# Projection units in pieces of six matmuls instead of three, and new orders for five engine queues

**Profiler page.** One profiled execution on the slowest core, in us unless ns is written; L12 is line 12 of the kernel. 1 busy time (PEld: TensorE's weight loads), 2 busy tenths in 40 slices (PEclk: granted clock), 3 DMA queues, 4 the chain that ended last, 5 costly groups with the idle time before them and its releaser, 6 DMA issues.

```text
span 696.8 us, 17753 instructions; the slowest of 8 cores (687.6 to 696.8 us)
## 1 busy us (share of the span) xinstructions
PE 666.9 (96%) x6873; PEld 477.5 (69%) x6873; DVE 458.2 (66%) x1140; ACT 329.5 (47%) x775; POOL 218.9 (31%) x473
## 2 busy tenths in 40 slices
PE   5989999999999998999999999999999999999893
PEld 3957944655676667867856677767796776898461
DVE  4899564889576634878366656787625766377754
ACT  5685343356447443583145433764214654554531
POOL 1440020656346125512511135442802621001011
PEclk9998899999999998999999999999999999999997
DMA  8754211243112103320021212201011231134002
GB/s 239 227 152 147 63 28 50 90 93 94 34 35 60 30 16 91 85 84 19 19 51 46 86 52 77 68 27 51 13 22 62 67 85 36 31 124 136 1 4 88
DMA packets 44355, 48.45 MB, mean 70 GB/s; under 512 B 27953, under 2 KB 31985, under 8 KB 44146
## 3 DMA queue, kind: packets, MB, share of 16 engines
q1 hardware_dynamic: 43840, 47.21, 24.1%
q10 hardware_dynamic: 434, 0.13, 0.1%
HBM read 40.21 MB, written 7.11 MB: 68 GB/s over the span
## 4 chain that ended last, share of the span: by engine, by line
PE 84%; DVE 5%; issue 2%; ACT 2%; DMA 1%; POOL 0%; SPq 0%; POOLq 0%; ACTq 0%; DVEq 0%
PE bank L818 50%; PE bank L1034 3%; PE bank L1059 3%; PE bank L1008 3%; PE bank L1090 2%; PE bank L959 2%; PE bank L979 2%; PE bank L1017 2%; PE bank L982 2%; PE bank L992 2%; PE bank L913 2%; PE bank L1046 2%; PE bank L924 2%; PE bank L831 2%; PE bank L963 1%
## 5 line engine op out<-in xcount | busy, mean ns | idle before, releaser
L818 PE MATMUL bank<-xTh,W 128*128 128x512 f16 (+3 forms) x944 | 282.9, 358 | 4.2 <-DVE xTl L1465 2.6
L818 PE MATMUL bank<-xTl,W 128*128 128x512 f16 (+3 forms) x472 | 167.6, 357 | 0.0
L818 PEld LDWEIGHTS bank<-xTh,W 128*128 128x128 f16 x944 | 92.6, 99 | 81.4 <-DVE xTl L1465 3.0
L818 PE MATMUL bank<-W,xTh 128*128 128x128 f16 x1280 | 114.7, 222 | 0.0
L818 PE MATMUL bank<-W,xTl 128*128 128x128 f16 x640 | 111.9, 221 | 0.0
L818 PEld LDWEIGHTS bank<-W,xTh 128*128 128x128 f16 x1280 | 101.2, 99 | 2.2 <-issue 0.8
L818 PEld LDWEIGHTS bank<-xTl,W 128*128 128x128 f16 x472 | 46.9, 99 | 27.5 <-issue 0.3
L818 PEld LDWEIGHTS bank<-W,xTl 128*128 128x128 f16 x640 | 63.5, 99 | 0.0
L1365 DVE SCALAR_TENSOR_TENSOR W<-wst,W 128x512 f16<-128x512 f32 x60 | 43.6, 755 | 26.0 <-ACT W L1097 26.0
L1782 POOL TENSOR_TENSOR A<-A,masks 128x512 f32<-128x512 f32 x16 | 21.1, 1324 | 95.0 <-DMA A<-g_scr 94.5
L1652 DVE CUSTOM_DVE_ANT_0 SC<-bank,keys 128x512 f32<-128x512 f32 (+2 forms) x64 | 38.8, 638 | 15.5 <-PE bank L1034 15.0
(11 more groups left out here) (222 smaller groups left out, 1313.3 us busy)
## 6 DMA issues: line engine op xcount, KB each, us to landing
wst<-in_w SPq DMA_DIRECT2D x30, 512.0 KB, 3.7
SC<-in_x SPq DMA_DIRECT2D x16, 512.0 KB, 5.6
A<-g_scr SPq DMA_DIRECT2D x16, 256.0 KB, 3.3
a_scr<-A SPq DMA_DIRECT2D x16, 256.0 KB, 2.0
wst<-in_w_out SPq DMA_DIRECT2D x4, 512.0 KB, 3.8
Cv<-in_w_out SPq DMA_DIRECT2D x4, 512.0 KB, 4.3
keys<-in_c_keys SPq DMA_DIRECT2D x1, 1024.0 KB, 10.0
A<-a_scr SPq DMA_DIRECT2D x64, 8.0 KB
```

The lines of the kernel that those rows point to most:

```text
L818: mm = pe.matmul(dst, lhs, rhs, start=start, stop=stop)
```

**Timings so far.**

| | before |
|---|---|
| median of 3 runs | 699.56 us |
| the profiled execution: time, span of its slowest core | 698.83 us, 696.8 us |
| spans of its 8 cores | 687.6 to 696.8 us |
| granted TensorE clock, slowest core and the others | 0.976, 0.984 to 0.989 |
| TensorE matmuls busy | 666.9 us (96%) |
| VectorE, ScalarE, GpSimd busy | 458.2, 329.5, 218.9 us |
| share of TensorE in the chain of work that ended last | 84% |

**Task.**

```python
h = rmsnorm(x, norm_w)                       # x: 2048 x 1024
proj = h @ w_in                              # 4104 columns
gq, gk, gv, gz, gb, ga, dq, dk, dvv, dz = split(proj)
# group A, 4 heads x 128: gated delta rule in chunks
qkv = silu(causal_depthwise_conv([gq, gk, gv], conv_w)); gq, gk = l2norm(gq), l2norm(gk)
m = strict_lower((k * beta) @ k.T * decay);  t_inv = inverse(I + m)
for each chunk:  v_new = u - w @ state       # a chain over the sequence
                 o     = q_dec @ state + a_qk @ v_new
                 state = state * exp(g_last) + k_dec.T @ v_new
o_a = rmsnorm(o, gdn_norm_w) * silu(gz)
# group B, 4 heads: causal softmax attention, two maps subtracted, ALiBi
o_b = rmsnorm((softmax(s0) - lam * softmax(s1)) @ dv) * silu(dz)
return rmsnorm(x + concat(o_a, o_b) @ w_out, final_norm_w)
```

**Patch.** The pieces of a projection unit become twice as large, 6 wide matmuls or 12 or 24 narrow ones where there were 3, 6 or 12. The lists of all five queues are set anew, with the same steps. Two projection units that are computed row tile by row tile at the start keep their four pieces. The banks in which units land follow from the order. Nothing of the arithmetic changes.

```diff
-PIECES = {"conv": 8, "dk": 8, "dv": 8, "z": 4, "q": 4, "dq": 4}
+PIECES = {"conv": 4, "dk": 4, "dv": 4, "z": 2, "q": 2, "dq": 2}
...
     "tensor": """
-        xb conv ba xb*2 dv conv*2 xb dv*2 conv ba*3 xb*2 dv conv*5 xb ba conv*3 xb*2 kq*4 xb kq*4 conv*3 xb conv*3
-        xb conv xb conv dv xb dv*2 ba*2 xb ba*3 xb ba*6 dv*7 gate dv gate dv*13 gram conv*32 kq*9 tv gram kq*10 tv
...
-        kq*7 gram s1 kq pt gq kq s2 kq s3 tv pt y kq s1 z2 kq*2 s2 kq*2 s3 kq pt s1 kq*2 s2 kq*2 s3 kq*2 s1 y kq s2
-        kq z2 s3 kq y kq s1 z2 tk conv*6 gram conv*2 s2 pt tv s3 z1*2 pv y s1 z1 z2 s2 z1 y s3 conv*2 z2 s1 conv y
...
-        pv s1 z0 sc s2 z2 s3 z0 ot z0*2 gq ot s1 y sc s2 sc s3 o sc s1 tk z2 o s2 oq ot s3 s1 s2 s3 ot pt s1 pt s2 o
-        s3 pt o s1 pt ot s2 s3 pv o*2 ot o*2
+        xb*2 conv xb ba conv*2 xb dv*3 ba conv ba xb*2 dv conv*3 xb conv xb kq*4 xb ba*4 xb*2 dv ba dv xb*2 ba*3 dv
+        ba xb ba xb dv ba xb dv ba dv ba dv*6 gate conv gate conv*7 gram kq*3 tv kq conv*12 kq gram kq*5 tv kq gram
...
+        pt kq y kq*2 z2 kq tk kq*5 gram s2 pt kq s3 kq s1 pt z0 s2 z0 pv dv*2 s3 dv s1 dv s2 dv s3 y s1 tv z2 s2 dv
+        s3 dv*2 s1 y conv s2 z2 s3 conv y s1 conv z2 s2 conv s3 conv*2 s1 gram s2 tk tv s3 dv*2 y s1 dv s2 z2 s3 dv
+        y dv z2 dv y s1 dv s2 z2 s3 dv s1 z1 s2 z1 s3 tk s1 sc*4 conv*3 s2 conv s2 s3 y tv s3 z2 s1 gq y s2 oq z2
...
+        s1 y s3 dv s1 dv s2 dv s3 z2 dv s1 y dv s2 z2 s3 dv s1 y dv*2 s2 conv s3 conv s1 pv s2 z2 s3 gq sc s1 oq z0 sc
+        s2 tk z0 s3 ot*2 s1 sc s2 sc s3 o s1 ot s2 ot o s3 o pt*2 o pt s1 pt s2 ot s3 pv o*2 ot o*2
     """,
     "scalar": """
...
     "vector": """
...
     "gpsimd": """
...
     "sync": """
...
```

More of the change, by code:

```diff
@@ L161 @@
     "tensor": """
-        xb conv ba xb*2 dv conv*2 xb dv*2 conv ba*3 xb*2 dv conv*5 xb ba conv*3 xb*2 kq*4 xb kq*4 conv*3 xb conv*3
-        xb conv xb conv dv xb dv*2 ba*2 xb ba*3 xb ba*6 dv*7 gate dv gate dv*13 gram conv*32 kq*9 tv gram kq*10 tv
-        kq*5 conv*12 kq*4 z0*2 gram sc z0*2 tv conv*2 sc conv*2 sc conv*2 sc conv*2 gram z1*4 conv*2 y conv*3 z2
-        conv*2 y conv*2 z2 conv pt*2 conv y conv*3 tk conv pt conv pt conv*3 tv z2 conv y conv*2 s2 conv s3 conv*2
-        s1 z2 s2 gram s3 conv*4 s1 conv*2 s2 y conv s3 z2 conv*3 s1 y conv s2 tk tv s3 conv*4 s1 conv*2 gram conv pv
@@ L167 @@
-        z2 oq conv sc s2 y conv s3 z2 s1 sc y conv sc z2 conv sc y conv s2 kq*2 s3 kq*2 s1 tk kq s2 kq z2 kq*4 s3
-        kq*7 gram s1 kq pt gq kq s2 kq s3 tv pt y kq s1 z2 kq*2 s2 kq*2 s3 kq pt s1 kq*2 s2 kq*2 s3 kq*2 s1 y kq s2
-        kq z2 s3 kq y kq s1 z2 tk conv*6 gram conv*2 s2 pt tv s3 z1*2 pv y s1 z1 z2 s2 z1 y s3 conv*2 z2 s1 conv y
-        s2 conv s3 z2 sc s1 sc z0*3 s2 sc s3 z0 dv s1 tk dv s2 dv*3 s2 s3 tv sc s3 dv y dv*2 z2 conv*7 s1 y conv oq
-        s2 z2 conv*2 y conv*2 tk conv s3 pt conv s1 conv gram s2 conv pt conv s3 conv pt conv*6 dv*7 s1 pt dv s2
@@ L172 @@
[L172 to L181, removed]
@@ L182 @@
-        s1 kq*2 s2 y kq s3 z2 kq s1 y kq tv kq s2 z2 sc kq*2 y kq z2 tk kq y kq s3 kq tk s1 z2 kq s2 dv*3 sc s3 dv*4
-        s1 dv*2 s2 dv*2 s3 dv*10 s1 pt*2 s2 dv*2 pt*2 y s3 dv*2 s1 z2 dv*2 s2 dv*3 s3 y dv*2 s1 conv*2 s2 conv*2 s3
-        pv s1 z0 sc s2 z2 s3 z0 ot z0*2 gq ot s1 y sc s2 sc s3 o sc s1 tk z2 o s2 oq ot s3 s1 s2 s3 ot pt s1 pt s2 o
-        s3 pt o s1 pt ot s2 s3 pv o*2 ot o*2
+        xb*2 conv xb ba conv*2 xb dv*3 ba conv ba xb*2 dv conv*3 xb conv xb kq*4 xb ba*4 xb*2 dv ba dv xb*2 ba*3 dv
@@ new lines @@
+        ba xb ba xb dv ba xb dv ba dv ba dv*6 gate conv gate conv*7 gram kq*3 tv kq conv*12 kq gram kq*5 tv kq gram
+        kq conv*6 z0*2 kq*2 gram z1 sc tv z1 conv sc tv conv sc conv sc conv y conv*2 z2 conv*2 y conv z2 conv*2 y
+        conv tk conv*3 pt*2 gram conv pt conv*2 z2 conv s2 conv pt y s3 conv*3 s1 pv s2 z2 s3 sc s1 y sc z2 s2 sc s3
+        y conv tk s1 sc kq*2 s2 gq tv z2 s3 oq y s1 z1 s2 z2 gram s3 z1 conv s1 conv*2 y conv z2 conv*4 kq pt kq*4
+        pt kq y kq*2 z2 kq tk kq*5 gram s2 pt kq s3 kq s1 pt z0 s2 z0 pv dv*2 s3 dv s1 dv s2 dv s3 y s1 tv z2 s2 dv
@@ new lines @@
+        s3 dv*2 s1 y conv s2 z2 s3 conv y s1 conv z2 s2 conv s3 conv*2 s1 gram s2 tk tv s3 dv*2 y s1 dv s2 z2 s3 dv
+        y dv z2 dv y s1 dv s2 z2 s3 dv s1 z1 s2 z1 s3 tk s1 sc*4 conv*3 s2 conv s2 s3 y tv s3 z2 s1 gq y s2 oq z2
+        gram s3 conv*4 y s1 pt*2 s2 z2 s3 tk conv*4 gram conv s1 pt*2 conv*2 pv s2 conv sc y sc conv sc tv conv sc
+        z2 conv y s3 conv z2 kq y kq conv*2 s1 conv s2 conv s3 pt conv*4 s1 kq s2 tk gram s3 kq*3 s1 kq s2 kq s3
+        kq*5 s1 kq s2 kq s3 tv kq pt*2 z2 s1 y kq s2 kq s3 z2 pt conv y conv pv z0*2 z2 sc*2 s1 conv s2 sc s3 y conv
@@ new lines @@
+        z2 s1 conv s2 conv s3 tk sc s1 gram dv s2 dv s3 tv dv y s1 dv s2 dv s3 dv s1 pt z2 s2 dv s3 dv s1 dv s2 y s3
+        z2 s1 pt*2 y dv*3 s2 z2 tv conv s2 tk s3 y conv s3 z2 s1 conv s2 y s3 pt z2 s1 conv s2 y conv s3 z2 conv*3
+        oq s1 conv s2 gq gram s3 tk conv*2 tv y conv z2 gram s1 conv*3 s2 conv s3 y s1 conv z2 s2 conv s3 y s1 conv
+        s2 tk z2 s3 conv s1 conv s2 conv s3 conv s1 tv conv s2 dv y s3 dv gram s1 z2 dv*2 s2 y conv z2 conv y s3 pv
+        z2 sc tk s1 conv s2 sc conv sc gram sc z1 s3 z1 kq s1 kq s2 kq tv y kq*2 s3 kq s1 kq z2 s2 kq y s3 kq s1 z2
@@ L186 @@
+        s2 kq s3 kq s1 pt*2 s2 y s3 pt z2 tk s1 pt s2 kq tv s3 s2 y pv s3 z2 s1 sc y s2 sc s3 z2 kq s1 y s2 kq s3 z2
+        s1 kq sc s2 tk kq s3 y s1 kq z2 kq s2 dv s3 sc y s1 dv*4 s2 z2 s3 dv s1 y s2 pt tk s3 z2 dv s1 pt*2 s2 dv pt
+        y s3 dv s1 dv s2 dv s3 z2 dv s1 y dv s2 z2 s3 dv s1 y dv*2 s2 conv s3 conv s1 pv s2 z2 s3 gq sc s1 oq z0 sc
+        s2 tk z0 s3 ot*2 s1 sc s2 sc s3 o s1 ot s2 ot o s3 o pt*2 o pt s1 pt s2 ot s3 pv o*2 ot o*2
     """,
     "scalar": """
-        xq w xq xb xq w xq xb*2 w xq w xb xq*3 conv xq convb xq xb dv xb xq xb xq conv xb*2 xq xb xq convb kq xq xb
@@ L189 @@
[L189 to L202, removed]
+        xq w xq*2 xb*2 w xq xb w xq w xb xq*3 conv xq xb convb dv xq xb*2 conv xq xb xq*2 convb xq kq xb*2 xq xb*2
@@ new lines @@
+        xq xb*3 dv xb gate dv gate dv gate*4 conv e2 convb gbm*2 conv gbm*2 tv convb kq conv convb conv convb conv w
+        kq w convb tv kq w conv w conv convb z0 convb kq w tv z1 tv w conv ex y w ex convb prg conv prg y prg*2 w
+        convb full y conv tk convb gbm pt*2 conv pt convb s2 conv pt y pv s2 y s2 full y conv tk ex s2 kq ex oq y
+        prg*2 e2 s2 prg*2 convb tv z1 gbm y convb conv w full conv w pt kq pt w y kq tk w gbm kq s2 pt w pt kq s2 z0
+        pv dv s2 y tv s2 convb*2 dv y s2 full w y conv s2 gbm w conv s2 tk tv y s2 dv y full y s2 dv s1 w s2 z1 tk
@@ new lines @@
+        gbm s3 s1 ex s2 ex s2 convb y prg*4 convb y s2 oq conv tv s3 e2 full convb y pt s2 pt conv tk gbm convb conv
+        pt*2 convb pv s2 conv y tv ex y ex conv prg y prg*3 convb full convb kq gbm s2 conv pt w conv w s2 tk kq w
+        s2 kq w kq s2 tv pt*2 convb y s2 w kq pt y convb conv w pv z0 full w s2 y s2 conv tk gbm ex s2 ex tv prg y
+        prg*2 dv s2 prg pt s2 dv s1 s2 y s3 full pt*2 y convb s1 dv s2 tv convb tk y s2 s3 gbm s2 y pt full conv s2
+        y convb gbm conv oq s2 convb tk tv y conv e2 convb s2 conv y s2 full convb y s2 tk conv s2 convb tv conv s2
@@ L203 @@
+        y gbm convb w dv s2 y full y w pv tk gbm s2 conv w ex z1 ex kq prg y tv convb s2 prg w prg*2 kq s2 w y s2
+        full kq s1 pt s2 pt y pt s3 tk pt s2 s1 tv s2 s3 y pv y s2 full y s2 kq s2 tk y kq s2 y ex*2 dv prg s2 prg*2
+        full prg y s2 pt tk pt s2 pt wo pt wo dv y s2 wo*2 dv y wo s2 wo full y wo s2 dv wo conv convb s2 pv oq s2
+        tk z0 ot*2 s2 ex*2 s2 ot s1 prg*4 ot s3 pt*3 s1 pt s2 ot s3 pv ot
     """,
     "vector": """
-        xa w_low*2 xb xa*2 w_low*2 xb*2 xa w_low*4 xb xa*2 tap*4 xa convb xa xb dv xb xa xb tap xa tap xb tap xa tap
@@ L206 @@
[L206 to L225, removed]
@@ L226 @@
-        ofin on o s1 pt ot s3 ofin pv o pvf o on ot o*2
+        w_low xa w_low xa xb xa xb w_low xb xa w_low*5 xb xa*2 tap*4 xb convb dv xa*2 xb xa tap xa tap*3 xb convb xa
+        kq xb*2 xa*2 xb*2 xa*2 xb*2 xa xb*2 dv xb gate*2 dv gate dv gate*4 tap*4 convb gram grama tap*4 convb kq
+        tap*4 convb tap*4 convb tap*2 w_low*2 gram grama tap*2 kq w_low*2 convb gram kq w_low*2 grama tap*3 w_low
+        tap w_low convb tap z0 tap*3 convb kq gram w_low*2 sc z1 grama sc*2 w_low*2 sc tap*4 w_low z2 w_low pr convb
@@ new lines @@
+        prg tap*4 w_low z2 w_low convb prg*3 tap*4 convb pt gram tap*4 z2 grama pt*2 convb pt s3 s1 pv z2 s3 sc s1
+        sc z2 sc s3 pvf s1 sc gq kq s3 z2 tap s1 pr tap*3 z2 gram s3 tap*2 grama s1 tap*2 convb z1 prg convb z2
+        w_low*2 prg*3 w_low pt w_low kq pt w_low*2 kq z2 w_low*2 kq gram pt s3 grama s1 w_low pt kq w_low z0 pv pvf
+        s3 s1 dv s3 tap*2 s1 tap*4 convb tap s3 tap z2 convb s1 dv z2 s3 s1 w_low*2 z2 s3 s1 w_low gram grama s3
```

(31 more changed lines are left out.)

**After the run.** Slower: a run takes 1.6% more time than it did.

| | before | after |
|---|---|---|
| median | 697.95 us (4 runs, 694.94 to 701.39) | 710.15 us (4 runs, 706.74 to 710.91) |
| ratio to before, 95% interval | | 1.0164, 1.0102 to 1.0226 |
| the profiled execution, span of its slowest core | 698.83 us, 696.8 us | 706.74 us, 704.7 us |
| spans of the 8 cores, their mean | 687.6 to 696.8, 690.1 us | 696.4 to 704.7, 700.8 us |
| TensorE matmuls busy | 666.9 us | 667.5 us |

A forecast was written before the change was run, and what follows sets the result against it. The prediction took TensorE to bound the kernel: 699.6 us, less 4 for borders between steps and 1 for the tail, gave 694.6 us. It predicted 695 us, 684 to 706 us for 8 in 10.

The forecast's parts named there:

- That TensorE bounds the kernel and the matmuls stay: TensorE busy without a gap from 150 to 250 and 450 to 550 us; no matmul removed or added.
- A quarter of the borders between small and large steps would go, worth 4 us: TensorE, 96 y and z2 steps: two borders each at 0.09 us, 17 us at most; a quarter taken as removed.
- 1 us less in the tail, from the same steps in another order: Last 57 us, TensorE idle for 13: same steps behind the last projection in slightly different order, 1 us less.
- The way to a slower kernel, recurrence steps waited for in order, 714 us: Waits of 0.48 us at 31 of 188 recurrence steps add 15 us; slower by over 1% had chance 0.18.
- The range: Whole kernel: 684 to 706 us for 8 in 10, around 695 us.
- the chance of 0.18 for slower: Whole kernel: 0.18 for slower by over 1%, beside 0.40 for faster by over 1% and 0.42 for within 1%.

The follow-up runs named there:

- the version with ten places mended: The changed kernel, pieces of six kept, with step order changed at ten places, the turn from head 0 to head 1 included; 1.0152 of the kernel before.
- the one with an eleventh: The ten-place version, with ScalarE also copying two recurrence results before two score-row exponentials at the turn of heads; 1.0087 of the kernel before.

**Why the prediction missed.**

The kernel was forecast at 695 us, 684 to 706, and took 710.15 us for 697.95. The main cause of the loss is that TensorE, which bounds the kernel, waits 10 us more, at single places where one engine's in-order list stands wrong against another's: TensorE comes to a step whose bank or operand isn't ready yet. An account of all distances between matmul starts has 21.8 us of such waits before and 31.8 us after, of 10.7 us more of mean core span. Shown by experiment is this for six places: in a version of the changed kernel with the large pieces kept, steps were moved by one to five places in the lists. Three of the waits were for ScalarE or VectorE, which had the needed step behind something else; at the other three TensorE's own list came to a step too early. This version runs at 1.000 (0.9965 to 1.0034) of the kernel before. Against the two profiles of the changed kernel its mean core span is 9.6 us shorter (692.1 for 701.7), of which 5.8 are waits and 3.6 the half clock that follows long waits. The other places, under 1 us each but for a few, weren't followed back one by one.

- **That TensorE bounds the kernel and the matmuls stay** held: 6,873 matmuls in both, 666.9 and 667.5 us busy. What doesn't follow from it is that the lists of the engines with spare time can be left out. VectorE is busy for 66% of the span and ScalarE for 47%, and their order made the longest new waits: at the probability transpose with 2.5 us of wait ScalarE stood idle for 2.6 us ahead of an exponential with the two copies behind it that TensorE needed. The forecast looked at TensorE's list alone.
- **A quarter of the borders between small and large steps would go, worth 4 us.** This step failed outright. The borders are as many after as before, 192: each of the 96 small steps still stands alone, as the next level's step has to wait for the one before it. And the sign of the neighbourhood was wrong: a recurrence step behind a small step doesn't save, it costs, since its two records then stand 0.213 us apart for 0.109 behind a wide matmul. 60 recurrence steps stand behind a small or a score step for 43 before, which is 1.8 us, and some 40 behind narrow f16 matmuls for 21 (0.165 us apart), which is 1.1 us. In place of minus 4 us the term is plus 3.0, as TensorE's work went from 647.4 to 650.4 us.
- **1 us less in the tail, from the same steps in another order.** The sign held, the premise didn't: the new list has 31 steps behind the last projection piece for 41, with 10 recurrence steps for 15. From the last recurrence step to the end it is about 1 us less (21.3 and 20.1 us), and behind the last projection piece the recurrence's waits alone fell by 3.2 us. So the term was too small, and most of what the kernel lost it lost ahead of this part.
- **The way to a slower kernel, recurrence steps waited for in order, 714 us.** The time was near by luck. The mechanism is there, but it is a small part: ahead of the last projection piece, where the pieces between the steps went, 11 recurrence steps of each core waited for 3 before, 3.3 us for 0.7 in all, and not 31 steps for 15 us. In the tail they waited less, so that in sum the recurrence went from 4.2 to 3.6 us. The waits grew at scores (0.5 to 4.3 us), probability transposes (0.3 to 2.5), levels of the inverse (1.2 to 2.8), inputs and projections (11.1 to 12.5) and outputs (3.8 to 4.6). Most of the loss is at the steps around the recurrence.
- **The range**, up to 706 us, was worked out as if only TensorE's own list could go wrong, and the chance of 0.18 for slower with it. Five new lists with 2,163 steps are five ways to stand wrong.

Two other explanations fell as the whole cause. With pieces of three put back into the new order, some of them moved past a short step, it took 1.0269 (1.02 to 1.0338) of the time before, and mended with pieces of six it took 1.000; so the size of the pieces alone isn't what makes the changed kernel slow. It isn't free either: joined in the old order and nothing else changed the large pieces took 1.0127 (1.008 to 1.0174), with 4.3 us of new waits at the recurrence ahead of the last projection piece, and the changed kernel has 2.6 us of that kind. A slow inverse isn't the whole: with most of GpSimd's part of it left out the mean core span fell by 3.3 us of the 10.7 in one run.

Still open: the mended version still has 5.0 us more waits than the kernel before and 3.0 us more work. It is level with it in time, and 2.0 us longer in mean core span, as it loses 5.8 us less to the clock; how much of that low loss of clock is luck isn't known; the ratio itself is of ten runs. In it the waits of the recurrence are 4.1 us above the kernel before ahead of the last projection piece and 3.2 us below it behind that piece; whether smaller pieces would give these 4.1 back in the mended order wasn't tried. At the turn of the heads a wait of 2.6 us (two score steps and the level's first step) couldn't be mended: moved by changes to one, two and three lists it came up as 3.1, 3.0 and 3.5 us at other steps. Whether a fourth list would end that wasn't tried.

**What to carry to other kernels.**

Where every engine has a fixed list, read who stood at the head of the list of the engine that a wait is put down to, not only that engine's name: an idle engine with the needed step second in line is mended by a swap. Three places of that kind and three in TensorE's own list were worth 1.6% here, clock included; of their 9.5 us of waits 3.7 came up at other steps. Changing one list's grain alone, with the four others made for the old one, made both kernels slower here (pieces joined in the old order +1.3%; pieces split in the new order, some moved past a short step, 1.1% above the changed kernel, 2.7% above the one before). And look again after each mend: where a wait only changed its place, at the turn of the heads, it came with a longer stretch of half clock (13.7 to 17.1 us) and cost more than it did.

**What the runs showed of the hardware.**

- A matmul with f32 operands of 128x128 is two records. The weights of a recurrence step take 0.189 us for a record on average, f16 weights 0.099 us. Behind a 0.216 us wide matmul the first load lies under that matmul, behind small steps it starts together with its own, and the same step takes 0.22 or 0.33 us. The Trainium skill, "TensorE: Matmul & The Clock Gate", section The mechanism, has weight loads pulled ahead of matmuls in flight when they go to the background weight buffer; this trace agrees that they are pulled ahead, with the load 0.21 us ahead of its own matmul behind a wide one; which buffer they go to it doesn't show.
- The Trainium skill, "TensorE: Matmul & The Clock Gate", section Back-to-back issue gap, gives 216 ns for an isolated 512-column matmul at full clock and about 131 ns in a stream of loads and matmuls. In all traces here a stream of 128x512 f16 matmuls, each with its own load, runs at 0.216 us between starts; the measurement decides.
- Long waits were mostly followed by half clock (granted 0.5 of full, 1.2 GHz). In the first profile of the changed kernel, start aside, there are 20 stretches of over 2.3 us without a matmul start on the 8 cores, and 15 were followed by it within 6 us. It lasted 3.4 or 6.8 us in these, but 13.7 to 17.1 us behind the 2.9 us wait of the version with ten places mended, and 10.2 or 13.7 us behind the 3.5 us wait of the one with an eleventh. The steps that followed ran for all of that time at half rate.
- The wait of a single step shows at the same place on all eight cores and in both profiles of the same kernel. Its length can differ much: 2.2 to 3.4 us at the probability transpose, 0.5 to 3.5 us at a score step, in one execution. The half clock differs from core to core too: in the kernel before the slowest core has a granted clock of 0.976 and takes 696.8 us, where the others have 0.984 to 0.989 and 687.6 to 691.4 us.
